# A decoder trunk in split float32: head outputs split one head later, the square sum packed in one matmul

### What is the reference?

```python
p1 = causal_block_probs(q[:, start:end, :, 0], k[:, :end, :, 0], start, scale)
p2 = causal_block_probs(q[:, start:end, :, 1], k[:, :end, :, 1], start, scale)
p = (p1 - lam * p2).astype(v.dtype)
outs.append(jnp.einsum('bhqk,bkhd->bqhd', p, v[:, :end]))
...
a = rms_norm(a, diff_subln_w[i]) * (1.0 - lam_init)      # over the 128 channels of a head
y_a = a.reshape(b, s, DIFF_V_WIDTH) @ w_o_diff[i]
y_b = mo.reshape(b, s, MLA_V_WIDTH) @ w_o_mla[i]
y_c = co.reshape(b, s, CROSS_WIDTH) @ w_o_cross[i]
```

### What does the change do?

The squares of a head are written as two tiles of 64 partitions, added, and their high and low part lie above each other in `sq_hi`, so that one matmul sums both. ScalarE, not VectorE, scales `p_b` by the first map's inverse sums. Tile h-1 of `outs` is split within head h for tiles 0 to 5, and the last head splits the ten others in a new order. The last square sum stands in front of tile 14. In the first layer the copy of weight slot 4 stands ahead of the gate copy. The added semaphores and counts are left out here.

```diff
-SPLIT = (8, 9, 10, 0, 1, 2, 3, 4, 12, 13, 11, 14, 15, 5, 6, 7)
+SPLIT = (0, 1, 2, 3, 4, 5, 8, 9, 10, 6, 12, 13, 11, 14, 15, 7)
...
             def head_squares(l, h):
                 pe.wait_ge(a_split.sem, a_split.at(l, "B", h, 1))
-                mm(proj[1][:, :], ones_r[:, :], sq_hi[:, :], start=True, stop=False)
-                mm(proj[1][:, :], ones_r[:, :], sq_lo[:, :], start=False, stop=True).then_inc(ssq_full.sem, 1)
+                mm(proj[1][:, :], ones_r[:, :], sq_hi[:, :], start=True, stop=True).then_inc(ssq_full.sem, 1)
...
                             if e == 0 and jj == 0:
+                                if k == 14:
+                                    pe.wait_ge(gate_copied.sem, gate_copied.at(l, "L", 0, 4))
+                                    head_squares(l, HEADS - 1)
                                 pe.wait_ge(outs_split.sem, outs_split.at(l, "E", 0, SPLIT.index(k) + 1))
...
-                            if jj == 0:
-                                pe.wait_ge(gate_copied.sem, gate_copied.at(l, "L", 0, 4))
-                                head_squares(l, HEADS - 1)
...
             def att_square(l, h):
                 act.wait_ge(att_full.sem, att_full.at(l, "B", h, 2))
                 act.wait_ge(ssq_full.sem, ssq_full.at(l, "B", h))
-                sc.activation(a_sq[:, :], att[:, :], ACT.Square, scale=float(P) ** -0.5).then_inc(a_squared.sem, 1)
-                sc.activation(sq_hi[:, :], att[:, :], ACT.Square, scale=float(P) ** -0.5).then_inc(a_squared.sem, 1)
+                act.wait_ge(att_read.sem, att_read.at(l, "B", h, 1))
+                sc.activation(a_sq[0:64, :], att[0:64, :], ACT.Square, scale=float(P) ** -0.5).then_inc(a_squared.sem, 1)
+                sc.activation(sq_up[0:64, :], att[64:P, :], ACT.Square, scale=float(P) ** -0.5).then_inc(a_squared.sem, 1)
+
+            def scale_first(l, h):
+                act.wait_ge(inv_ready.sem, inv_ready.at(l, "B", h, 1))
+                for t in range(NT):
+                    s = p_b[:, q_off(t):q_off(t) + (t + 1) * P]
+                    ins = sc.activation(s, s, ACT.Copy, scale=stat["d1"][3][:, t:t + 1])
+                ins.then_inc(p_scaled.sem, 1)
+
+            def att_sum_high(l, h):
+                act.wait_ge(a_added.sem, a_added.at(l, "B", h, 1))
+                copy(sq_hi[0:64, :], a_sq[0:64, :]).then_inc(a_high.sem, 1)
...
             def head(l, h):                       # ScalarE
                 causal_high(l, h, 0, 1)
+                scale_first(l, h)
+                if h:
+                    act.wait_ge(att_read.sem, att_read.at(l, "B", h))
+                    outs_high(l, h - 1)
...
                 values_high(l, n)
+                att_sum_high(l, h)
...
                 if l == 0:                        # ScalarE, new_layer
...
                             sc.activation(mem_hi[:, k, :], ...)
+                    split_ahead(l, "N", 0, 1)
...
                     rms(l, "N1", 0, 0, r=rstd_x)
-                    split_ahead(l, "N", 0, 1)
                     keep_memory(1, 3)
...
+            def square_add(l, h):                 # VectorE
+                ve.wait_ge(a_squared.sem, a_squared.at(l, "B", h, 2))
+                v.tensor_tensor(a_sq[0:64, :], a_sq[0:64, :], sq_up[0:64, :], ALU.add).then_inc(a_added.sem, 1)
+
             def square_low(l, h):
-                ve.wait_ge(a_squared.sem, a_squared.at(l, "B", h, 2))
-                ve.wait_ge(att_read.sem, att_read.at(l, "B", h, 1))
-                v.tensor_tensor(sq_lo[:, :], a_sq[:, :], sq_hi[:, :].bitcast(F32), ALU.subtract).then_inc(a_split.sem, 1)
+                ve.wait_ge(a_high.sem, a_high.at(l, "B", h, 1))
+                v.tensor_tensor(sq_hi[64:P, :], a_sq[0:64, :], sq_hi[0:64, :].bitcast(F32), ALU.subtract).then_inc(a_split.sem, 1)
...
             def head(l, h):
-                invert(l, "B", h, 1, "d1")
-                chain(normalise(p_b, stat["d1"][3], q_off, lambda t: (t + 1) * P))
+                invert_first(l, h)
...
                 att_mla(l, h)
+                if h:
+                    outs_low(l, h - 1)
                 causal_low(l, h, 1, 0)
...
                 maxima(l, "B", n, 0, "m", MLA_SCALE)
+                square_add(l, h)
                 values_low(l, n)
                 square_low(l, h)
```

More of the change, by code:

```diff
@@ L207, in build_trunk @@
         sq_hi = at("sq_hi", 46 * KB, [P, SEQ], F32R)
-        sq_lo = at("sq_lo", T + 38 * KB, [P, SEQ], F32R)
+        sq_up = at("sq_up", T + 38 * KB, [P, SEQ])
         q_sum_hi = at("q_sum_hi", T + 42 * KB, [P, SEQ], F32R)
@@ L326, in build_trunk @@
         a_squared = Tally(sem("a_squared"), "act", B=(2, HEADS))
+        inv_ready = Tally(sem("inv_ready"), "ve", B=(1, HEADS))
+        p_scaled = Tally(sem("p_scaled"), "act", B=(1, HEADS))
+        a_added = Tally(sem("a_added"), "ve", B=(1, HEADS))
+        a_high = Tally(sem("a_high"), "act", B=(1, HEADS))
         a_split = Tally(sem("a_split"), "ve", B=(1, HEADS))
@@ L363, in build_trunk @@
         y_scaled = [sem("y_scaled0"), sem("y_scaled1")]
-        vec_step = Tally(sem("vec_step"), "ve", N1=(4, 1), C=(2, CROSS), A=(1, 1), P=(14, 1), B=(15, HEADS - 1), L=(9, 1),
+        vec_step = Tally(sem("vec_step"), "ve", N1=(4, 1), C=(2, CROSS), A=(1, 1), P=(14, 1), B=(13, HEADS - 1), L=(7, 1),
                          E=(4, 2), N2=(4, 1), G=(2, FT // 2))
@@ L372, in build_trunk @@
             *gate_loaded, gate_scaled, ssq_full, ssq_read, rms_ready, tile_ready, rstd_done, rstd_stored, rstd_loaded, kv_done,
-            kv_squared, kv_meaned, kv_rooted, kv_ready, kv_flipped, a_squared, a_split, pair_ready, pair_hi, pair_lo, gl_ready, memh_hi, memh_lo,
+            kv_squared, kv_meaned, kv_rooted, kv_ready, kv_flipped, a_squared, inv_ready, p_scaled, a_added, a_high, a_split, pair_ready, pair_hi, pair_lo, gl_ready, memh_hi, memh_lo,
             outs_split_hi, outs_split, sig_ready, od_used, om_used, oc_used, mix_ready,
@@ L1288, in last_head @@
                 split_ahead(l, "L", 0, 2)
+                scale_first(l, h)
+                act.wait_ge(flip_full.sem, flip_full.at(l, "B", h, 4))
+                exps(l, "B", h, 2, "d2", p_a, DIFF_SCALE)
                 store_gate(l, "L", 0, 1, GATES_L + 1)
+                copy_gate(l, "L", 0, 2, 0, 2)
+                split_ahead(l, "L", 0, 3)
+                att_mla(l, h)
+                for k in SPLIT[6:9]:
+                    outs_high(l, k)
                 for b in range(2):
@@ L1296, in last_head @@
                     load_gates(l, 0, e)
[L1297 to L1302, removed]
                 store_gate(l, "L", 0, 2, GATES_L + 2)
-                for k in SPLIT[3:5]:
-                    outs_high(l, k)
-                att_mla(l, h)
                 causal_high(l, h, 1, 0)
@@ L1309, in last_head @@
                 split_ahead(l, "L", 0, 4)
+                act.wait_ge(att_read.sem, att_read.at(l, "B", h))
+                for k in SPLIT[9:11]:
+                    outs_high(l, k)
                 store_gate(l, "L", 0, 3, GATES_L + 3)
-                outs_high(l, SPLIT[5])
                 causal_high(l, h, 1, 1)
-                for k in SPLIT[6:9]:
-                    outs_high(l, k)
+                outs_high(l, SPLIT[11])
+                act.wait_ge(att_read.sem, att_read.at(l, "B", h, 1))
+                outs_high(l, SPLIT[12])
                 copy_gate(l, "L", 0, 4, 0, 4)
-                outs_high(l, SPLIT[9])
                 store_gate(l, "L", 0, 4, GATES_L + 4)
-                act.wait_ge(att_read.sem, att_read.at(l, "B", h, 1))
-                outs_high(l, SPLIT[10])
+                outs_high(l, SPLIT[13])
                 att_square(l, h)
-                for k in SPLIT[11:15]:
-                    outs_high(l, k)
+                outs_high(l, SPLIT[14])
+                att_sum_high(l, h)
                 split_ahead(l, "E", 0, 0)
-                act.wait_ge(att_read.sem, att_read.at(l, "B", h))
                 rms(l, "B", h, 0, proj[1])
@@ L1679, in invert, with invert_first @@
                 chain(v.reciprocal(inv[:, :], total[:, :]))
+            def invert_first(l, h):
+                ve.wait_ge(exp_done.sem, exp_done.at(l, "B", h, 8))
+                v.reciprocal(stat["d1"][3][:, :], stat["d1"][2][:, :]).then_inc(inv_ready.sem, 1)
             def normalise(p, inv, off, size):
@@ L1784, in both_maps @@
                 chain(v.tensor_scalar(lam_scale[:, :], stat["d2"][3][:, :], gl[:, G_LAM:G_LAM + 1], None, ALU.mult))
+                ve.wait_ge(p_scaled.sem, p_scaled.at(l, "B", h, 1))
                 for t in range(NT):
@@ L1835, in last_head @@
                 causal_low(l, h, 0, 1)
-                invert(l, "B", h, 1, "d1")
-                chain(normalise(p_b, stat["d1"][3], q_off, lambda t: (t + 1) * P))
+                invert_first(l, h)
                 maxima(l, "B", h, 2, "d2", DIFF_SCALE)
                 both_maps(l, h)
-                for k in SPLIT[0:3]:
+                att_mla(l, h)
+                for k in SPLIT[6:9]:
```

(9 more changed lines are left out.)

### What does the profiler show before the change?

One profiled execution on the slowest core, in us unless ns is written; L12 is line 12 of the kernel. 1 busy time (PEld: TensorE's weight loads), 2 busy tenths in 40 slices (PEclk: granted clock), 3 DMA queues, 4 the chain that ended last, 5 costly groups with the idle time before them and its releaser, 6 DMA issues.

```text
span 1971.2 us, 28871 instructions
## 1 busy us (share of the span) xinstructions
PE 1950.9 (99%) x9343; PEld 1635.6 (83%) x9343; DVE 1071.5 (54%) x1950; ACT 896.4 (45%) x1584; POOL 1080.4 (55%) x1423
## 2 busy tenths in 40 slices
PE   7999999999999999999999999999999999999998
PEld 6888888888888888888888888888888888888887
DVE  6546898887754333321144559889876543333211
ACT  6444655656544322233344446665574342222332
POOL 5555445444565555557765645444545555555674
PEclk9999999999999999999999999999999999999999
DMA  5543223224543333333344332322346333333332
GB/s 175 146 138 102 75 75 91 81 80 129 187 147 102 97 96 96 96 112 96 101 136 124 108 91 82 90 75 81 89 147 206 115 96 96 96 96 94 87 90 92
DMA packets 356382, 212.62 MB, mean 108 GB/s; under 512 B 14584, under 2 KB 340286, under 8 KB 355776
## 3 DMA queue, kind: packets, MB, share of 16 engines
q1 hardware_dynamic: 338366, 173.34, 30.6%
q10 hardware_dynamic: 17922, 38.04, 5.4%
HBM read 190.88 MB, written 20.45 MB: 107 GB/s over the span
## 4 chain that ended last, share of the span: by engine, by line
PE 95%; DVE 2%; issue 1%; POOL 1%; ACT 1%; DMA 0%; SPq 0%; POOLq 0%; ACTq 0%
PE proj L605 24%; PE proj L607 23%; PE proj L606 23%; PE score L605 2%; PE score L607 2%; PE score L606 2%; PE flip L659 2%; PE score L641 2%; PE score L822 1%; PE score L820 1%; PE score L645 1%; PE score L644 1%; PE att L586 1%; PE att L587 1%; PE att L585 1%
## 5 line engine op out<-in xcount | busy, mean ns | idle before, releaser
L567 POOL TENSOR_TENSOR w_lo<-raw,w_hi 128x256 fp32r<-128x256 f32 x1376 | 1075.0, 813 | 869.4 <-ACT w_hi L1107 868.1
L605 PE MATMUL proj<-h_hi,w_hi 128*128 128x512 f32 x1584 | 626.2, 395 | 0.4 <-DVE mid L1638 0.4
L607 PE MATMUL proj<-h_hi,w_lo 128*128 128x512 f32 x1584 | 618.0, 390 | 0.0
L606 PE MATMUL proj<-h_lo,w_hi 128*128 128x512 f32 x1584 | 616.9, 389 | 0.0
L1107 ACT ACTIVATE w_hi<-raw 128x1024 fp32r<-128x1024 f32 x344 | 362.9, 1056 | 208.3 <-DMA raw<-in_w_down 57.0
L607 PEld LDWEIGHTS proj<-h_hi,w_lo 128*128 128x128 f32 x1584 | 297.3, 188 | 63.1
L605 PEld LDWEIGHTS proj<-h_hi,w_hi 128*128 128x128 f32 x1584 | 297.6, 188 | 59.9 <-issue 1.5
L606 PEld LDWEIGHTS proj<-h_lo,w_hi 128*128 128x128 f32 x1584 | 297.8, 188 | 59.3 <-issue 0.2
L605 PE MATMUL proj<-hid_hi,w_hi 128*128 128x512 f32 x330 | 129.0, 391 | 0.0
L607 PE MATMUL proj<-hid_hi,w_lo 128*128 128x512 f32 x330 | 128.5, 389 | 0.0
L606 PE MATMUL proj<-hid_lo,w_hi 128*128 128x512 f32 x330 | 128.4, 389 | 0.0
(11 more groups left out here) (420 smaller groups left out, 3175.7 us busy)
## 6 DMA issues: line engine op xcount, KB each, us to landing
raw<-in_w_in SPq DMA_DIRECT2D x224, 256.0 KB, 3.1
raw<-in_w_gate_up SPq DMA_DIRECT2D x176, 256.0 KB, 2.9
raw<-in_w_down SPq DMA_DIRECT2D x96, 192.0 KB, 2.5
gate_in<-gate_scratch ACTq DMA_DIRECT2D x48, 256.0 KB, 4.2
gate_scratch<-gate_out ACTq DMA_DIRECT2D x46, 256.0 KB, 2.0
raw<-in_w_mem_kv SPq DMA_DIRECT2D x32, 256.0 KB, 2.9
raw<-in_w_o_diff SPq DMA_DIRECT2D x32, 256.0 KB, 2.9
raw<-in_w_out SPq DMA_DIRECT2D x32, 256.0 KB, 2.9
```

Source lines behind the costliest of these rows:

```text
L567: ins = g.tensor_tensor(w_lo[s][:, cols], raw[s % 2][:, cols], w_hi[s][:, cols].bitcast(F32), ALU.subtract)
L605: mm(o, hi[:, c:c + width], rh, start=start and k == 0, stop=False)
L606: mm(o, hi[:, c:c + width], rl, start=False, stop=False)
L607: ins = mm(o, lo[:, c:c + width], rh, start=False, stop=stop and k == n - 1)
```

### What were the times without the change?

| | before |
|---|---|
| median of 3, us | 1973.37 (1973.23 to 1973.6) |
| profiled execution, us | 1973.0 |
| its span, us | 1971.2 |
| granted TensorE clock | 0.999 |
| TensorE matmul busy | 1950.9 us, 99% |
| VectorE busy | 1071.5 us, 54% |
| ScalarE busy | 896.4 us, 45% |
| GpSimd busy | 1080.4 us, 55% |

### Did it help?

Run time stayed within half a per cent, down by 0.31%.

The changed kernel takes 1967.3 us (median of 8, 1967.1 to 1967.68) against 1973.46 us before (8 runs, 1973.05 to 1973.84): 6.16 us less, ratio 0.9969 with a 95% interval of 0.996 to 0.9977. The forecast was 1969.0 us with a range from 1967.6: right way, too small a gain.

What follows compares the result with a forecast made beforehand. The prediction took TensorE, busy for 99% of the span, to bound the kernel. Its terms summed as -3.6 - 1.2 + 0.4 = -4.4 us, so 1969.0 us, with a range of 1967.6 to 1971.6 us.

Steps and rivals of the forecast that it cites:

- A removed matmul gives 0.227 us, sixteen give 3.6 us: Heads' square sums on TensorE: one of two matmuls goes, the next begins 0.23 us after it; 3.6 us won.
- The early copy of weight slot 4 takes away a 1.41 us wait, 1.2 us stay: First layer: high copy 2.3 us earlier, GpSimd taken as releaser; TensorE's wait goes, some may return; 1.2 us won.
- The scaling of `p_b` on ScalarE falls into idle time: In the heads: the scaling on ScalarE falls into idle time; no term for it in the sum.
- a charge of 0.4 us: Last head's narrowly fitting square-sum chain: 0.2 us charged a layer, +0.4 us in the sum.
- The longer chain leaves 0.5 us at a head's transpose, and 0.2 us a layer are charged at the last head: Square-sum chain delays next exponentials about 0.9 us, leaving about 0.5 us before `p_a`'s transpose; last head charged 0.2 us a layer.
- The strongest way to the other side: Serial chain over 1 us late for the transpose in fourteen heads, some 14 us idle, near 1982 us; chance of slower 0.08.
- The earlier splits of `outs` fall into idle time and are worth nothing themselves: In the heads: the splits of `outs` fall into idle time; no term for them in the sum.

### Why the forecast fell short: a term left at zero

The result of 6.16 us less has three sources: the matmul that each square sum lost (3.6 us), the scaling of `p_b` on ScalarE (1.6) and the earlier copy of weight slot 4 (1.1). The main one is the matmul. With the two matmuls put back in the changed kernel it took 1970.6 us, 3.6 us more by comparison with the kernel before on the same chip.

**A removed matmul gives 0.227 us, sixteen give 3.6 us.** Right. With the second matmul back, each of the sixteen sums showed a step of 0.23 us. The listed 389 ns would have given 6.2 us, the size of the whole result, for a wrong reason. The Trainium skill, "TensorE: Matmul & The Clock Gate", section "Step-by-step: what each phase is for", has the drain of one matmul overlapped by the fill of the next, so that a stream costs about its columns each. The trace agrees in kind: each is listed with 389 ns and the next starts 227 ns after it.

**The early copy of weight slot 4 takes away a 1.41 us wait, 1.2 us stay.** Right in mechanism, GpSimd and not the named ScalarE copy being the releaser: with this edit alone the 1.4 us wait vanished. GpSimd was done with the slot at 38.0 instead of 40.4, while the named copy ended a little later than before (38.20 against 37.98). It kept 1.1 us by the times, 0.9 by the trace.

**The scaling of `p_b` on ScalarE falls into idle time.** This is the step that failed. It is true of ScalarE, where the work went, but the forecast gave no worth to VectorE, from where it came. VectorE's rotated query released TensorE's fourth weight unit in two heads, 0.2 us each time, as the page before said in the row of the largest TensorE group ("0.4 <-DVE mid L1638 0.4"). The page showed only a part of what this was worth: in each of the two heads the unit started 0.41 us earlier after the move, and in six other heads about 0.1 us earlier. With this edit alone the kernel took 1971.72 us against 1973.35, 1.6 us less. Added to the rest it makes -3.6 - 1.6 - 1.1 = -6.3 us, the measured 6.16 within what the runs vary. Of the 1.8 us by which the forecast of 4.4 fell short, this term is 1.6 and most of the rest is a charge of 0.4 us that never came due.

**The longer chain leaves 0.5 us at a head's transpose, and 0.2 us a layer are charged at the last head.** Nothing was lost at either place. In the changed kernel the last sum's parts were ready at 1464.9 and TensorE asked at 1465.55; the normalised `p_a` was ready at 1394.27 and its transpose came at 1394.76. The slack was estimated well, the charge of 0.4 us was not needed.

**The strongest way to the other side: the chain too late in every head, near 1982 us.** It did not happen in the change, but it was close. With the packing alone the kernel took 1975.78 us, 2.4 us more than before. In thirteen heads the 0.2 us gained was waited away, not at the transpose but some fifteen microseconds later at the rotated query, and stage E lost another 1.5 us a layer to waits. With the whole change less the scaling on ScalarE it took 1975.56 us, 8 us above the changed kernel. So that edit is worth 1.6 us alone and 8 inside the change, and the packing is worth -2.4 alone and +3.6 inside it.

**The earlier splits of `outs` fall into idle time and are worth nothing themselves.** Half right. TensorE waits for nothing in the heads of the changed kernel. But with all sixteen splits in the last head, the last head's other work in its old order and all else changed the kernel took 1970.06 us, 2.8 us more: VectorE then came 1.6 us late to the last normalised tile, and TensorE waited for tile 7 and for the gates behind it. So the forecast had this term at nothing where the last head needed it for the longer chain of its sum. How much of it is the number of splits and how much the order of the last head was not run apart.

What stays open: why without the scaling on ScalarE the loss was 8 us, about twice what the waits of the kernel with the packing alone had led to expect. The rows point to the split of `outs` on VectorE, which was long (1.09 us) in every other head, just ahead of the large waits; it was not run apart. The 0.6 us between the difference of the medians and that of the two profiled spans is the spread of single executions: the one profiled before lies 0.46 us below its median, the one profiled after 0.38 above.

### What carries over to other kernels?

Price a moved instruction on both engines: look up what the engine that gets rid of it releases, in the list of waits and in the chain of back-to-back work behind it, before calling the move free. When an edit lengthens a chain that ends just in time, the gain and the loss may be the same size in each iteration, as they were here with the packing alone. An edit that shortens the same chain can then be worth far more beside the first than alone, here 8 us against 1.6. For the bottleneck engine count start to start, not the listed duration.

### What did the runs show of the hardware?

VectorE's two row copies waited for the GpSimd subtraction that was running when they began. In the kernel before they lie inside GpSimd's subtractions in all 32 cases and took 0.84 to 0.87 us, but for two of 0.51. In the changed kernel the first copy comes ahead of the subtractions in 14 of 16 cases, and then both copies took 0.42 us. The rows of head 0 of the first layer, VectorE and GpSimd, before:

```profile
208.54 0.84 DVE L1726 COPY mqT<-gate_in 32x512 f32<-32x512 f32 x1
209.40 0.87 DVE L1727 COPY mkT<-k_nope 64x512 f32<-64x512 f32 x1
...
207.49 3.38 POOL L567 TENSOR_TENSOR w_lo<-raw,w_hi 128x256 fp32r<-128x256 f32 x4 [4.54 <-ACT w_hi L1107]
```

and after:

```profile
205.98 0.42 DVE L1751 COPY mqT<-gate_in 32x512 f32<-32x512 f32 x1
206.41 0.42 DVE L1752 COPY mkT<-k_nope 64x512 f32<-64x512 f32 x1
...
206.76 2.82 POOL L571 TENSOR_TENSOR w_lo<-raw,w_hi 128x256 fp32r<-128x256 f32 x4 [4.54 <-ACT w_hi L1110]
```

The four subtractions took 3.38 us beside the copies and 2.82 with them out of the way, so both sides lose. Taken one by one, each of the 32 copies before ends 0.28 or 0.29 us after the end of a subtraction, however long before that end it began: 0.56 to 0.59 us for the long ones, 0.23 us for the two short ones, of which this is one:

```profile
172.72 0.51 DVE L1726 COPY mqT<-gate_in 32x512 f32<-32x512 f32 x1 [6.39 <-ACT k_nope L1107]
```

The Trainium skill, "SBUF — State Buffer", section "SBUF: two separate sides", says that the two engines share one pair of ports under an exclusive lock. The rows agree: the copy ends at a fixed distance from the end of the subtraction, as behind a lock, where a slower mode would give it a fixed length.

Moving the scaling so freed VectorE of 1.80 us of work and of 0.87 us of waiting in the copies a head. In the last full head of the changed kernel the query was ready 1.3 us ahead of TensorE, where it had been about 0.1 us late before. The same scaling takes about as long on either engine: 1.80 us on VectorE, 1.91 us on ScalarE.
